# The start of a hybrid RG-LRU, attention and mixture-of-experts layer: modulation columns, norm and first projection input made in another way

## The chip, the cores and the metric

The kernel runs on one core of one Trainium2 chip, as a single launch. The metric is the device time of the whole program in microseconds; lower is better. The engines are TensorE (PE; its weight loads are listed apart as PEld), VectorE (DVE), ScalarE (ACT), GpSimd (POOL) and SyncE (SP), which issues most of the DMAs.

## The reference, cut to what matters

One layer (DEPTH is 1) for 128 context tokens and 512 latent tokens, T = 640 tokens of D = 1024 channels. All is in float32. What the change touches is the first two lines of the layer:

```
sh1, sc1, g1, sh2, sc2, g2 = silu(c) @ w_ada + b_ada      # for c_ctx and for c: two vectors of 6*1024
h = x * rsqrt(mean(x*x) + 1e-6) * norm_g[0] * (1 + sc1) + sh1
x_rnn, gate_rnn, q, k, v, gates = split(h @ w_in)         # w_in is 1024 x 7168
```

Behind that come the bidirectional RG-LRU branch, the neighbourhood attention with a learned relative-position bias `rpb` (16 heads, 15 x 31), the merge and output projections, and the mixture of 16 experts. The change also touches how `rpb` gets into the form in which the attention adds it to its scores.

## The kernel before

Activations lie with channels on the 128 partitions, so `x` is a tile `xin` of 8 channel blocks (KT = 8) by 640 tokens. A product in full precision is done as three products of rounded parts: every weight tile is split into `wHi` (rounded by ACT, L1009) and `wLo` (the remainder, by POOL, L606), and h into `hHi` and `hLo`. An output tile is made in two halves of 320 tokens, 24 products each (L711): for every block k the pairs wHi·hHi, wHi·hLo, wLo·hHi. Eighty weight tiles pass through two buffers (`wRaw`), SP loading them.

The order of all work is written out by hand, one instruction list for each engine, with semaphores between them. Before the first output tile stands a prologue:

- SP issues `cvec`, the constants, `x` as one transfer, the eight chunks of `w_ada` for shift and scale (`ada0`, 256 columns each, 1 MB each), two weight tiles, the masks and router, then 16 small transfers that spread `rpb` into the zeroed buffers `rg` (L428), and 16 that write the result to DRAM as `bias_rows` (L432). The loop of the layer then waits for these (`bias_out`) before it reads a bias tile.
- ACT squares x block by block (L1000), PE sums the squares over channels with a matrix of ones (L685), DVE and ACT turn the sum into 1/rms (L1354, L1017, L1357), DVE multiplies x by it (L1368).
- PE multiplies silu(c) as the stationary side (two columns) with the `w_ada` chunk as the moving side, 256 columns at a time (L671). The result is two rows; DVE copies them out (L1373), PE turns them into columns with small products (L677), DVE adds the bias (`mod`, L1376) and makes `amul` = norm_g·(1 + scale) (L1363).
- For every block, ACT writes hHi = xin·amul + shift, rounded, in two pieces, context and latent tokens (L1023); DVE makes the same sum unrounded in `hn` (L1387) and from it `hLo` (L1393). PE starts the first half of tile 0 block by block as `hl_ok` counts up.

POOL zeroes `rg`, makes `wLo` of tile 0, then waits for all eight blocks of hLo (`hl_ok`) before it zeroes `xpad` and `gx` and makes `wLo` of tile 1. ACT makes wHi of tile 1 (the call of `high` at the head of step 0 of the first iteration) behind its last piece of hHi. A matrix product in float32 stands in the trace as two weight loads and two matmuls; the counts of the rows are of those.

Of the kernel before, what the change touches and what calls it, by code (L numbers as in the profile page):

```python
# [18 lines left out]
F32 = mybir.dt.float32  # L19
# [3 lines left out]
ALU = mybir.AluOpType  # L23
# [3 lines left out]
P = 128  # L27
# [72 lines left out]
NPAR = 16  # L100


def build(nc, xT, cT, w_ada, w_ada_late, b_ada, norm_g, final_g, wtiles, par_in, pack, rpb, w_router, r_bias,
# [88 lines left out]
    hn = [s0(f"hn{i}", [T]) for i in range(2)]  # L192
    assert s0.at[0] <= late
    srg = region(gone)
    rg = [srg(f"rg{i}", [HEADS, 48]) for i in range(2)]
# [82 lines left out]
    def C(name):  # L278
# [9 lines left out]
    ones_ok, rg_zero, rg_in, bias_out = sem("ones_ok"), sem("rg_zero"), sem("rg_in"), sem("bias_out")  # L288
    bias_in, lw_hi, lw_lo, ada_ev = sem("bias_in"), sem("lw_hi"), sem("lw_lo"), sem("ada_ev")
    tab_zero, spill_zero = sem("tab_zero"), sem("spill_zero")  # L290
    row0_mm, row0_ok, row0_tp, xn_ok, ada_tp = (sem("row0_mm"), sem("row0_ok"), sem("row0_tp"), sem("xn_ok"),
                                                sem("ada_tp"))
    csil_ok, amul_ok = sem("csil_ok"), sem("amul_ok")
    sq_ok, ss_mm, ms_ok, rt_ok = sem("sq_ok"), sem("ss_mm"), sem("ms_ok"), sem("rt_ok")
    rstd_ok, hn_ok, hh_ok, hl_ok = sem("rstd_ok"), sem("hn_ok"), sem("hh_ok"), sem("hl_ok")
# [40 lines left out]
    biasd = nc.dram_tensor("bias_rows", (KT, P, ROWS * 96), F32, kind="Internal").ap()  # L336
# [75 lines left out]
    def _(sp):  # L412
# [23 lines left out]
        def iteration(m, q, project):
            i = 2 * m + q
            for c in range(5 if project else 4):
# [4 lines left out]
                if project:  # L443
# [220 lines left out]
    def _(pe):  # L664
# [3 lines left out]
        def ada(out, w):  # L668

            for k in range(KT):  # L670
                x = mm(out, csil[:, k, :], w[:, k, :], start=(k == 0), stop=(k == KT - 1))  # L671
            return x

        def ada_columns(first, row):

            for t in range(row.shape[1] // P):
                x = mm(PS[:, 7, bass.ds(256 + 2 * first + 2 * t, 2)], row[:, t * P:(t + 1) * P], C("ident")[0:2, 0:2],  # L677
                       start=True, stop=True)
            return x

        def sum_squares(sq, k, ok0, bank, b):

            pe.wait_ge(sq_ok, ok0 + k + 1)
            for h in range(2):
                x = mm(PS[:, bank + h, 0:HALF], ones[:], sq[b][:, h * HALF:(h + 1) * HALF],  # L685
                       start=(isinstance(k, int) and k == 0), stop=(isinstance(k, int) and k == KT - 1))
            x.then_inc(ss_mm, 1)

        pe.wait_ge(ones_ok, 1)
        for k in range(KT):  # L690
            sum_squares(sqx, k, 0, 0, k % 2)
# [10 lines left out]
        def tile_half(n, b, h, bank, xh, xl, made=None):  # L702
# [1286 lines left out]
```

## Time and profile before

| what | us |
|---|---|
| median of 3 runs | 1258.24 |
| lowest and highest of them | 1254.63, 1263.15 |
| the profiled execution, its own time | 1252.31 |
| its span, first to last instruction | 1250.7 |
| PE busy | 1133.3 (91%) |
| DVE busy | 886.6 (71%) |
| ACT busy | 674.0 (54%) |
| POOL busy | 261.6 (21%) |

The span is that of one execution taken by the profiler. The share of an engine is a mean over stages with different limits; what the change is worth has to be read from the prologue and from the first output tiles.

### The profile page before, as it was taken

What the parts mean: (1) busy time and instruction counts of PE and PEld (TensorE: products, weight loads), DVE (VectorE), ACT (ScalarE), POOL (GpSimd) and SP (SyncE); (2) the same over time, 40 slices, a digit from 0 to 9 for tenths busy, and PEclk for the clock granted to TensorE, in tenths of its full rate; (3) what the DMA queues carried; (4) which work ended last, traced back from release to release, by engine and by line L of the source; (5) the groups of instructions that cost most, each with busy time, mean ns of one, the idle gap of its engine ahead of it and who ended that gap; (6) DMA issues with size and microseconds to landing.
All of it is one profiled execution on the core that took longest, in us unless ns stands there. A gap on an engine that the chain in (4) does not pass through costs nothing.

```text
span 1250.7 us, 19842 instructions
## 1 busy us (share of the span) xinstructions
PE 1133.3 (91%) x7122; PEld 1037.4 (83%) x7122; DVE 886.6 (71%) x1224; ACT 674.0 (54%) x1015; POOL 261.6 (21%) x146
## 2 busy tenths in 40 slices
PE   5899999999999999969999999994799999999950
PEld 3499989899898989969999999994688888888840
DVE  3464866869686967766555564845589999999928
ACT  3245666575756666662222222435477788778724
POOL 0132222122122221204333332311111011110011
PEclk9989999899999989979999999997899999999985
DMA  9623712121222212113444325729699999999945
GB/s 369 162 95 105 222 39 77 56 78 39 76 68 65 79 36 81 56 34 135 138 150 148 135 101 195 246 97 321 211 353 399 424 413 413 410 422 415 391 140 204
DMA packets 70082, 237.60 MB, mean 190 GB/s; under 512 B 17888, under 2 KB 37632, under 8 KB 61696
## 3 DMA queue, kind: packets, MB, share of 16 engines
q1 hardware_dynamic: 65264, 219.36, 47.5%
q0 software_dynamic: 4752, 17.30, 4.2%
q8 instruction: 48, 0.79, 0.3%
q14 instruction: 18, 0.15, 0.0%
HBM read 212.50 MB, written 26.76 MB: 191 GB/s over the span
## 4 chain that ended last, share of the span: by engine, by line
PE 47%; DMA 3%; DVE 2%; ACT 1%; issue 1%; POOL 0%; DVEq 0%; POOLq 0%; SPq 0%; ACTq 0%
PE PS L932 23%; PE PS L711 20%; DMA h_rows<-hrow 2%; PE PS L924 1%; PE PS L809 1%; PE PS L851 1%; PE PS L945 1%; DVE xo L1888 1%; DVE xo L1890 0%; ACT hrow L1239 0%; DMA G<-slot_rows,slotI 0%; DVE yo L1900 0%; POOL wLo L606 0%; DMA hS<-h_rows,idxI 0%; DVE WgLo L1827 0%
## 5 line engine op out<-in xcount | busy, mean ns | idle before, releaser
L606 POOL TENSOR_TENSOR wLo<-wRaw,wHi 128x1024 fp32r<-128x1024 f32 x80 | 207.5, 2594 | 587.4 <-ACT wHi L1009 587.4
L711 PE MATMUL PS<-hHi,wHi 128*128 128x320 f32 x896 | 290.0, 324 | 10.6 <-issue 5.4
L711 PE MATMUL PS<-hLo,wHi 128*128 128x320 f32 x896 | 281.4, 314 | 0.0
L711 PE MATMUL PS<-hHi,wLo 128*128 128x320 f32 x896 | 281.4, 314 | 0.0
L711 PEld LDWEIGHTS PS<-hHi,wHi 128*128 128x128 f32 x896 | 173.3, 193 | 13.9 <-issue 9.0
L711 PEld LDWEIGHTS PS<-hLo,wHi 128*128 128x128 f32 x896 | 173.0, 193 | 0.0
L711 PEld LDWEIGHTS PS<-hHi,wLo 128*128 128x128 f32 x896 | 172.4, 192 | 0.0
L1009 ACT ACTIVATE wHi<-wRaw 128x1024 fp32r<-128x1024 f32 x80 | 84.1, 1051 | 58.1 <-PE PS L711 45.8
L1560 DVE SCALAR_TENSOR_TENSOR acc<-adaL,csil,acc 128x512 f32<-128x512 f32 x112 | 104.1, 986 | 10.0 <-DMA adaL<-in_w_ada_late 9.5
L1827 DVE TENSOR_TENSOR WdLo<-Wd,WdHi 128x2048 fp32r<-128x2048 f32 x34 | 76.4, 2288 | 13.4 <-ACT WdHi L1225 13.4
L1416 DVE TENSOR_TENSOR PtLo<-PS,PtHi 128x384 fp32r<-128x384 f32 (+1 forms) x80 | 40.0, 500 | 64.2 <-ACT PtHi L1044 63.4
L1827 DVE TENSOR_TENSOR WgLo<-Wg,WgHi 128x2048 fp32r<-128x2048 f32 x34 | 76.3, 2287 | 9.3 <-ACT WgHi L1225 9.3
L1827 DVE TENSOR_TENSOR WuLo<-Wu,WuHi 128x2048 fp32r<-128x2048 f32 x36 | 80.8, 2284 | 2.6 <-ACT WuHi L1225 2.5
L1107 ACT ACTIVATE Sb<-Sb,nmax 128x384 f32<-128x384 f32 (+1 forms) x80 | 45.0, 564 | 50.2 <-DVE nmax L1439 50.2
L1044 ACT ACTIVATE PtHi<-PS 128x384 fp32r<-128x384 f32 (+1 forms) x80 | 35.8, 447 | 65.6 <-PE PS L784 65.6
L1225 ACT ACTIVATE WgHi<-Wg 128x2048 fp32r<-128x2048 f32 x34 | 63.3, 1910 | 7.8 <-DMA Wg<-in_experts 7.8
L1225 ACT ACTIVATE WuHi<-Wu 128x2048 fp32r<-128x2048 f32 x36 | 66.8, 1909 | 0.0
L633 POOL COPY idxc<-idxI 128x1 int32 (+1 forms) x16 | 17.4, 1090 | 223.1 <-PE PS L924 223.1
L1225 ACT ACTIVATE WdHi<-Wd 128x2048 fp32r<-128x2048 f32 x34 | 63.0, 1906 | 0.0
L932 PE MATMUL PS<-WgHi,hSH 128*128 128x512 f32 x144 | 57.3, 398 | 4.8 <-DVE hSL L1833 4.8
L932 PE MATMUL PS<-WuHi,hSH 128*128 128x512 f32 x144 | 57.8, 402 | 0.0
L932 PE MATMUL PS<-WgLo,hSH 128*128 128x512 f32 x144 | 57.0, 396 | 0.0
(319 smaller groups left out, 2778.4 us busy)
## 6 DMA issues: line engine op xcount, KB each, us to landing
wRaw<-in_wtiles SPq DMA_DIRECT2D x80, 512.0 KB, 3.4
Wu<-in_experts SPq DMA_DIRECT2D x18, 2048.0 KB, 9.7
Wg<-in_experts SPq DMA_DIRECT2D x18, 2048.0 KB, 10.9
Wd<-in_experts SPq DMA_DIRECT2D x17, 2048.0 KB
adaL<-in_w_ada_late SPq DMA_DIRECT2D x32, 512.0 KB, 4.2
slot_rows<-Ys SPq DMA_DIRECT2D x18, 512.0 KB, 10.6
ada<-in_w_ada SPq DMA_DIRECT2D x8, 1024.0 KB, 17.7
slot_rows<-tab SPq DMA_DIRECT2D x10, 512.0 KB, 6.6
```

The costliest lines, as they stand in the source:

```text
L606: nc.gpsimd.tensor_tensor(wLo[b][:], wRaw[b][:], wHi[b][:].bitcast(F32), ALU.subtract).then_inc(w_lo, 1)
L633: seq.step(nc.gpsimd.tensor_copy(idxc[b][:], idxI[:, bass.ds(t, 1)]))
L711: r = mm(PS[:, bank, 0:HALF], w[:, k, :], x[:, k, cols], start=(k == 0 and w is wHi[b] and x is xh), stop=(k == KT - 1 and w is wLo[b]))
L809: x = mm(PS[:, bank, c:c + 1], acc[:, g, t * P:(t + 1) * P], ones[:, 0:1], start=True, stop=True)
L932: x = mm(out, lhs[l][:, k, :], rhs[r](k)[:, cols], start=(k == 0 and l == r), stop=(k == n - 1 and l == 1))
L1009: A(wHi[b][:], wRaw[b][:], ACT.Copy).then_inc(w_hi, 1)
L1044: A(PtHi[:, 0:nt, hh * P:(hh + 1) * P], PS[:, 6, 0:nt * P].rearrange("p (t q) -> p t q", q=P), ACT.Copy).then_inc(pt_hi, 1)
L1107: A(Sb[(blk + b) % 2][hh][:, 0:w], Sb[(blk + b) % 2][hh][:, 0:w], ACT.Exp, scale=-1.0, bias=nmax[hh][:], accum_out=psumr[:, hh:hh + 1]).th ...
L1225: A(W_hi[x][:, k:k + 4], Wraw[x][:, k:k + 4], ACT.Copy).then_inc(W_hi_ok[x], 1)
L1416: v.tensor_tensor(PtLo[:, 0:nt, cols], PS[:, 6, 0:nt * P].rearrange("p (t q) -> p t q", q=P), PtHi[:, 0:nt, cols].bitcast(F32), ALU.subtra ...
L1560: y = v.scalar_tensor_tensor(acc[:, g, :], w, c1, acc[:, g, :], ALU.mult, ALU.add)
L1827: y = v.tensor_tensor(W_lo[x][:, k:k + 4], Wraw[x][:, k:k + 4], W_hi[x][:, k:k + 4].bitcast(F32), ALU.subtract)
```

## The change

Six edits, all in the prologue:

1. `w_ada` chunks become the stationary side (128 columns at a time) and silu(c), two columns, the moving side. The products land as columns at once: no row copies, no turning. The scale half (chunks 4 to 7) is made first, the shift half (chunks 0 to 3) behind it, in two banks.
2. ACT still squares x, but DVE adds the squares of the eight blocks into `sxS`, and PE sums over channels once, between the two halves of edit 1.
3. ACT scales xin by `amul` in place (Copy), DVE multiplies by 1/rms half by half; the shift is added last: ACT writes hHi = xin + shift, DVE makes hLo = (xin + shift) − hHi in one instruction, the first 320 tokens of all blocks ahead of the rest. PE's second half of tile 0 now waits block by block too.
4. SP loads x as two transfers, the chunks 4 to 7, weight tile 0, the chunks 0 to 3, weight tile 1.
5. The host lays out `bias_rows`; the 32 transfers for it, the buffers `rg` and the waits on `bias_out` go.
6. POOL makes `wLo` of tile 0 behind `ada0_mm` and the zeroing of `xpad` and `gx`, and no longer waits for hLo.

```diff
-        sp.dma_start(xin[:], xT).then_inc(x_in, 16)
-        for c in range(ADA0):
+        for k, s_ in ((0, x_in), (4, x2_in)):
+            sp.dma_start(xin[:, k:k + 4], xT[:, k:k + 4]).then_inc(s_, 16)
+        for c in range(ADA0 // 2, ADA0):
             sp.dma_start(ada0[c][:], w_ada[c]).then_inc(ada0_in[c], 16)
-        for n in range(2):
-            sp.dma_start(wRaw[n][:], wtiles[n]).then_inc(raw_in[n], 16)
+        sp.dma_start(wRaw[0][:], wtiles[0]).then_inc(raw_in[0], 16)
+        for c in range(ADA0 // 2):
+            sp.dma_start(ada0[c][:], w_ada[c]).then_inc(ada0_in[c], 16)
+        sp.dma_start(wRaw[1][:], wtiles[1]).then_inc(raw_in[1], 16)
...
-        low(0, 0)
-        pool.wait_ge(hl_ok, KT)
+        pool.wait_ge(ada0_mm, 1)
         nc.gpsimd.memset(xpad[:], 0.0)
         nc.gpsimd.memset(gx[:], 0.0).then_inc(x_zero, 1)
 
+        low(0, 0)
...
-        for k in range(KT):
-            sum_squares(sqx, k, 0, 0, k % 2)
-        for r in range(ADA0 // 2 + 1):
-            if r < ADA0 // 2:
-                for c in (2 * r, 2 * r + 1):
-                    pe.wait_ge(ada0_in[c], 16)
-                    x = ada(PS[0:2, 2 + r, c % 2 * ADA:(c % 2 + 1) * ADA], ada0[c])
-                x.then_inc(row0_mm, 1)
-            if r:
-                pe.wait_ge(row0_ok, r)
-                ada_columns(4 * (r - 1), sqx[(r - 1) % 2][0:2, 0:2 * ADA]).then_inc(row0_tp, 1)
+        for half in (1, 0):
+            for c in range(half * ADA0 // 2, (half + 1) * ADA0 // 2):
+                pe.wait_ge(ada0_in[c], 16)
+                for t in range(ADA // P):
+                    n = 2 * c + t
+                    for k in range(KT):
+                        x = mm(PS[:, 6 + half, 2 * n:2 * n + 2], ada0[c][:, k, t * P:(t + 1) * P], csil[:, k, :],
+                               start=(k == 0), stop=(k == KT - 1))
+            x.then_inc(ada0_mm, 1)
+            if half:
+                pe.wait_ge(sx_ok, KT - 1)
+                for h in range(2):
+                    x = mm(PS[:, h, 0:HALF], ones[:], sxS[:, h * HALF:(h + 1) * HALF], start=True, stop=True)
+                x.then_inc(ss_mm, 1)
...
-        high(0, 0)
...
-        act.wait_ge(xn_ok, KT)
         act.wait_ge(amul_ok, 1)
         for k in range(KT):
-            scaled(hHi[:, k, :], xin[:, k, :], k, 0, 0).then_inc(hh_ok, 1)
+            for g, cols in enumerate((slice(0, NP), slice(NP, T))):
+                x = A(xin[:, k, cols], xin[:, k, cols], ACT.Copy, scale=amul[:, 0, k, g:g + 1])
+            x.then_inc(xs_ok, 1)
+        high(0, 0)
+        act.wait_ge(amul_ok, 2)
+        for h in range(2):
+            for k in range(KT):
+                act.wait_ge(xn_ok, h * KT + k + 1)
+                for g, c0, c1 in PIECES[h]:
+                    x = A(hHi[:, k, c0:c1], xin[:, k, c0:c1], ACT.Identity, bias=mod[:, k, g:g + 1])
+                x.then_inc(hh_ok, 1)
...
+        for k in range(1, KT):
+            dve.wait_ge(sq_ok, k + 1)
+            if k > 1:
+                dve.wait_ge(sx_ok, k - 1)
+            v.tensor_tensor(sxS[:], sxS[:], sqx[k % 2][:], ALU.add).then_inc(sx_ok, 1)
...
+        dve.wait_ge(ada0_mm, 1)
+        st(mod_made(1))
         seq.last()
         amuls(0).then_inc(amul_ok, 1)
+        inv_rms(1, 1, 0)
+        for h in range(2):
+            cols = slice(h * HALF, (h + 1) * HALF)
+            for k in range(KT):
+                dve.wait_ge(xs_ok, k + 1)
+                v.tensor_tensor(xin[:, k, cols], xin[:, k, cols], rstd[:, cols], ALU.mult).then_inc(xn_ok, 1)
+        dve.wait_ge(ada0_mm, 2)
+        mod_made(0).then_inc(amul_ok, 1)
+        dve.wait_ge(amul_ok, 2)
+        dve.wait_ge(xn_ok, 2 * KT)
+        for h in range(2):
+            for k in range(KT):
+                dve.wait_ge(hh_ok, h * KT + k + 1)
+                for g, c0, c1 in PIECES[h]:
+                    x = v.scalar_tensor_tensor(hLo[:, k, c0:c1], xin[:, k, c0:c1], mod[:, k, g:g + 1],
+                                               hHi[:, k, c0:c1].bitcast(F32), ALU.add, ALU.subtract)
+                x.then_inc(hl_ok, 1)
```

`PIECES` is (context tokens 0 to 128, latent 128 to 320) for the first half and (latent 320 to 640) for the second; `mod_made(half)` adds the bias to 16 columns of the bank of that half.

## Rows read from the trace of the kernel before

**Rows 1.** The page: granted PE clock in tenths, in 40 slices of the span.

```profile
PEclk9989999899999989979999999997899999999985
```

**Rows 2.** Timeline of PE: start us, duration, engine, line, instruction, count, idle before.

```profile
13.19 5.68 PE L685 MATMUL PS<-sqx,ones 128*128 128x320 f32 x13 [13.19 <-ACT sqx L1000]
22.76 1.25 PE L685 MATMUL PS<-sqx,ones 128*128 128x320 f32 x4
23.94 13.97 PE L671 MATMUL PS<-ada,csil 128*2 128x256 f32 x64
53.80 1.94 PE L677 MATMUL PS<-cst,sqx 2*128 2x2 f32 x16
58.61 0.61 PE L711 MATMUL PS<-hHi,wHi 128*128 128x320 f32 x1 [2.87 <-DVE hLo L1393]
...
74.14 0.31 PE L711 MATMUL PS<-hHi,wHi 128*128 128x320 f32 x1
```

**Rows 3.** Timeline of PE's weight loads, DVE, ACT and POOL in the prologue.

```profile
15.99 0.34 PEld L685 LDWEIGHTS PS<-sqx,ones 128*128 128x128 f32 x1 [0.20 <-issue]
16.52 0.34 PEld L685 LDWEIGHTS PS<-sqx,ones 128*128 128x128 f32 x1 [0.20 <-issue]
...
25.68 4.15 DVE L1357 RECIPROCAL acc<-acc 128x640 f32<-128x640 f32 x1 [0.80 <-ACT acc L1017]
29.86 5.97 DVE L1368 TENSOR_TENSOR xin<-xin,acc 128x640 f32<-128x640 f32 x8
...
56.28 8.83 ACT L1023 ACTIVATE hHi<-xin,mod,amul 128x128 fp32r<-128x128 f32 x16 [21.75 <-DVE amul L1363]
...
69.87 2.46 POOL L606 TENSOR_TENSOR wLo<-wRaw,wHi 128x1024 fp32r<-128x1024 f32 x1
```

**Rows 4.** The tile ada: issue of its eight transfers and their time to landing.

```profile
L418 SPq DMA_DIRECT2D ada<-in_w_ada x8: 432/452/988, 3.5 to 7.5; - x8
...
DMA to landing us min/median/max: 11.2/17.7/24.6
```

**Rows 5.** Timeline of PE: router products of 16 and 1 columns, a weight load each.

```profile
839.92 1.18 PE L851 MATMUL PS<-wrt,xa 128*128 128x16 f32 x10
...
842.07 0.60 PE L851 MATMUL PS<-wrt,xa 128*128 128x16 f32 x4
...
844.13 1.42 PE L857 MATMUL PS<-ones,sqa 128*128 128x1 f32 x6
845.41 0.88 PE L895 MATMUL PS<-cst,xa 128*128 128x128 f32 x3
```

**Rows 6.** Windows: length, PE, PEld, DVE, ACT, POOL busy, granted clock, DMA share, GB/s.

```profile
842.00:843.00 1.00, 1.00 (x11) 1.00 (x11) 0.00 (x0) 0.93 (x1) 0.00 (x0) 1.00 0.64 229
843.50:844.00 0.50, 0.50 (x4) 0.50 (x4) 0.00 (x0) 0.00 (x0) 0.00 (x0) 0.50 1.09 459
851.00:852.00 1.00, 1.00 (x11) 0.93 (x9) 0.93 (x3) 1.00 (x3) 0.95 (x2) 1.00 1.17 492
62.00:64.00 2.00, 1.60 (x6) 1.20 (x5) 1.96 (x5) 2.00 (x5) 0.00 (x0) 0.50 0.91 280
127.00:128.00 1.00, 1.00 (x6) 1.00 (x5) 0.99 (x2) 1.00 (x3) 0.65 (x1) 0.50 1.03 287
```

**Rows 7.** ACT groups by shape, first 130 us: busy us, mean ns, idle before.

```profile
L1009 ACT ACTIVATE wHi<-wRaw 128x1024 fp32r<-128x1024 f32 x9 | 9.4, 1048 | 7.8 <-DMA wRaw<-in_wtiles 7.8
...
L1000 ACT ACTIVATE sqx<-xin 128x640 f32<-128x640 f32 x8 | 5.8, 734 | 9.8 <-DMA xin<-in_xT 5.2 <-PE PS L685 4.5
```

**Rows 8.** Line L606 up to 110 us: ns min/median/max, first and last start.

```profile
L606 POOL TENSOR_TENSOR wLo<-wRaw,wHi x7: 2410/2416/3422, 34.6 to 106.8; 128x1024 fp32r<-128x1024 f32 x7
```

**Rows 9.** Timeline of SP and ACT: reload of the weight buffers, rounding of tile 2.

```profile
61.16 24.55 SPq L441 DMA_DIRECT2D wRaw<-in_wtiles x4
...
74.69 1.05 ACT L1009 ACTIVATE wHi<-wRaw 128x1024 fp32r<-128x1024 f32 x1
```

**Rows 10.** Timeline of PE: a pause in iteration 1.

```profile
125.39 0.39 PE L711 MATMUL PS<-hHi,wHi 128*128 128x320 f32 x1 [2.45 <-issue]
```

More of the change, by code:

```diff
@@ L191, in build @@
     sqx = [s0(f"sqx{i}", [T]) for i in range(2)]
-    hn = [s0(f"hn{i}", [T]) for i in range(2)]
+    sxS = s0("sxS", [T])
     assert s0.at[0] <= late
-    srg = region(gone)
-    rg = [srg(f"rg{i}", [HEADS, 48]) for i in range(2)]
     p2 = region(keep.at[0])
@@ L994, in _ @@
         A(pt2[:], pt1[:], ACT.Exp, scale=-1.0).then_inc(par_e, 1)
[L995 to L1000 removed]
         for k in range(KT):
[L1003 removed]
+            act.wait_ge(x_in if k < 4 else x2_in, 16)
+            if k >= 3:
+                act.wait_ge(sx_ok, k - 2)
+            A((sqx[k % 2] if k else sxS)[:], xin[:, k, :], ACT.Square).then_inc(sq_ok, 1)
         def high(n, b):
@@ L1017, in _ @@
         A(rstd[:], rstd[:], ACT.Sqrt).then_inc(rt_ok, 1)
-        high(0, 0)
-        def scaled(dst, buf, k, norm, n):
-            for g, cols in enumerate((slice(0, NP), slice(NP, T))):
-                x = A(dst[:, cols], buf[:, cols], ACT.Identity, scale=amul[:, norm, k, g:g + 1],
-                      bias=mod[:, 3 * norm * KT + k, g:g + 1])
-            return x
-        act.wait_ge(xn_ok, KT)
         act.wait_ge(amul_ok, 1)
         for k in range(KT):
-            scaled(hHi[:, k, :], xin[:, k, :], k, 0, 0).then_inc(hh_ok, 1)
+            for g, cols in enumerate((slice(0, NP), slice(NP, T))):
[9 more added lines that the diff above has]
+                x.then_inc(hh_ok, 1)
         def iteration(m, q, project):
@@ L1130, in iteration @@
                             wait(act, qk_mm, 2 * BLOCKS * (i - 1))
-                        if h == 0 and c == 1 and first:
-                            act.wait_ge(bias_out, 16 * 16)
                         if h == 0 and c == 2:
@@ L1378, in _ @@
+        dve.wait_ge(ada0_mm, 1)
+        st(mod_made(1))
         seq.last()
         amuls(0).then_inc(amul_ok, 1)
-        dve.wait_ge(amul_ok, 1)
-        dve.wait_ge(xn_ok, KT)
-        for k in range(KT + 1):
-            if k < KT:
-                if k >= 2:
-                    dve.wait_ge(hl_ok, k - 1)
-                for g, cols in enumerate((slice(0, NP), slice(NP, T))):
-                    x = v.tensor_scalar(hn[k % 2][:, cols], xin[:, k, cols], amul[:, 0, k, g:g + 1],
-                                        mod[:, k, g:g + 1], ALU.mult, ALU.add)
-                x.then_inc(hn_ok, 1)
-            if k >= 1:
-                dve.wait_ge(hh_ok, k)
-                dve.wait_ge(hn_ok, k)
-                v.tensor_tensor(hLo[:, k - 1, :], hn[(k - 1) % 2][:], hHi[:, k - 1, :].bitcast(F32), ALU.subtract) \
-                    .then_inc(hl_ok, 1)
+        inv_rms(1, 1, 0)
@@ L1943 @@
     par[:, :, 11:13] = columns(arr("state_lru")[0, 0]).transpose(0, 2, 1)
+    r, c, kr, w = np.ogrid[0:ROWS, 0:WIN, 0:ROWS, 0:48]
+    dc = w - c - 1
+    rows = np.where((dc >= 0) & (dc < 31), arr("rpb")[0][:, ROWS - 1 + kr - r, np.clip(dc, 0, 30)], np.float32(0.0))
+    rows = rows.reshape(KT, 2, ROWS, 2, GC, ROWS, 48).transpose(0, 3, 2, 4, 5, 1, 6).reshape(KT, P, ROWS * 96)
     pack = np.zeros((KT + 1, P, PACK), np.float32)
```

69 lines of the change are left out of this document (13 added, 56 removed).

## The prediction

> **What bounds the kernel now.** I read the page first: PE is busy 91% of the span, by the table above, and its granted clock is near full in almost every slice [rows 1]. So time is lost where PE does something other than the big products or does it slowly, and the prologue is such a place. The timeline of the start shows it: the first product of tile 0 starts at 58.61, and tile 1 starts at 74.14 [rows 2]. From there PE has no hole for tens of microseconds, and what sits around it is tied to it. So I take the start of tile 1 as the milestone: what it moves by, the end moves by.
>
> Up to 74.14 the chain is [rows 2, 3]: ones products on the squares, 13.19 to 24; `w_ada` products and turning, 23.94 to 55.74, PE never idle; mod, amul, then hHi on ACT from 56.28 and hLo on DVE, which releases PE at 58.61; tile 0 at the pace of hLo; tile 1. The weights of tile 1 are no limit: their remainder is made from 69.87 to 72.33.
>
> **The change, part by part.**
>
> *Squares on DVE.* 32 ones matmuls (16 products), 10.8 us ahead of the `w_ada` work, become 4 between its halves. Seven DVE additions of 128x640 at 0.75 us (5.97 / 8, [rows 3]) are 5.2 us, beside the 27 us of PE's first half that I work out below. No cost; without that cover it would be those 5.2.
>
> *When PE can start.* The first chunk of `w_ada` lands at 3.54 + 11.2 = 14.7 us [rows 4]. The same bytes stand ahead of it in the new order, so 14.7 again; the others follow about 2.5 us apart ((7.5 + 24.6 − 14.7) / 7), faster than PE will use them, weight tile 0 between them included.
>
> *The new columns.* 16 column tiles by 8 blocks are 128 products, so 256 weight loads with 256 matmuls of 2 columns. Old and new count differ less than it seems: 128 old matmuls at 13.97/64 = 0.218 us are 28 us [rows 2]. What one new pair takes depends on the clock, and this trace shows it at both levels. The router's products are of the same kind, a fresh 128x128 load for 16 or 1 columns: 20 of them from 839.92 to 842.07, 0.108 us each at the granted 1.0; (845.41 − 844.13)/6 = 0.213 us at 0.50, which is 1.2 GHz [rows 5, 6]. In that stretch PE and PEld were busy without a pause, and the clock still fell between 843.0 and 843.5: weight loads with few moving columns did not hold it. It rose again, by 851, under the 128-column turning products [rows 6].
>
> The new prologue starts at the low level. The first ones matmuls before show that: 0.53 us apart at 16, as the loads do [rows 3], twice the (23.94 − 22.76)/4 = 0.3 of later [rows 2]; there it took four microseconds of 320-column products to rise. The new work has 2 columns per load. I take it that the clock does not rise. The row nearest in shape says so, and in 58 to 68, where the first 24 products of tile 0, 0.267 us each for 320 columns at 1.2 GHz, were spread over 11 us, it did not rise either [rows 2, 6]. Bounds: 0.108 and 0.213; I take 0.213.
>
> First half: 14.7 + 128 × 0.213 = 42.0. Four ones matmuls at 0.53: 44.1. Second half: 71.4, with the tail of the last one 71.6. Before, the same point was 55.74. This is 15.9 later.
>
> *Rows and turning gone.* Four copies and 32 turning matmuls (4 us) go; they are inside the 55.74.
>
> *Norm.* Before, the reciprocal ended at 29.83, 5.8 after the ones sum at 24.01 [rows 2, 3]; so now from 44.1 to 49.9, the root done 4.2 earlier. ACT's 16 scaling pieces take 8.83 like the old hHi [rows 3], 46 to 55; DVE's 16 half multiplications (half of 0.75 and a little more, 0.41) follow, to 58.5. ACT rounds weight tile 0 at 55 to 56, POOL has its remainder by 59.5, behind a wait (`ada0_mm`, 42) that holds up only two memsets and this. All is hidden by PE's second half to 71.6. If PE were fast this cover would be gone: the first rival.
>
> *h.* One DVE addition less in the chain: ACT starts 0.35 after PE's end (0.54 before): 71.95. ACT writes 8 × (128 + 192) and 8 × 320 columns, 24 pieces instead of 16. Price from both sides: 16 pieces in 8.83 for 5120 columns [rows 3] at 0.83 ns each (1048 − 734 over 384, [rows 7]) leave 0.285 us a piece, so 24 × 0.285 + 4.27 = 11.1; without a scale operand, at the 0.20 of rounding and squaring [rows 7], 9.1. I take 10.2: end 82.1. DVE's one instruction in place of two keeps up, 0.5 us a block against 0.8 and 0.5. PE does tile 0 behind it and ends about 83.3. From the last column to there it is 11.7 us, against 18.4 before: this is what halves and the moved scale give back.
>
> *What is late next.* ACT rounds weight tile 1 behind its last piece: 82.1 + 1.05 = 83.2, and POOL's remainder takes 2.46 (to 3.42, [rows 3, 8]): 85.8. PE waits for it about 2.5 us. Tile 1 starts at 85.9 against 74.14: **+11.8**, with the bounds of ACT (−1.1, +0.9) and POOL (+1.0) 10.7 to 13.7.
>
> *Bias rows, SP.* 32 transfers and two waits go. They held SP to 61.16, and the reload of the first weight buffer behind them; but that tile is rounded only at 74.69, when tile 0 has released its place [rows 9]. Nothing in the chain above waited for either. So nothing; −0.5 at best, for transfers that share the DMA engines. POOL's zeroing of `rg` stood ahead of nothing that was late.
>
> Sum for the profiled execution: 1252.3 + 11.8 = 1264.1. That execution lies 0.5% under the median of the runs; for the median I forecast 1258.2 + 11.8 = **1270**.
>
> **Rivals.**
>
> *1. The clock rises in the prologue (faster).* Low for four microseconds as before, then 0.108: first half ends at 14.7 + 3.8 + 110 × 0.108 = 30.4, ones sum 31.5, second half 45.3. Then the norm decides with PE: root by 33.3, reciprocal 37.5, ACT's scaling to 42.1, DVE's second half multiplications to 46. hHi from 46.3, +10.2 + 1.05 + 2.6: tile 1 at 60.1, −14.0: 1244. For it: PE is busy without a pause, and it did rise in the old prologue. Against it: [rows 5, 6]. It decides at the point where the pairs step from 0.213 to 0.108.
> The Trainium skill ("TensorE: Matmul & The Clock Gate", Part 1, and the table at its end) says that keeping TensorE continuously busy brings the full clock; by that rule this rival is the outcome. The same page ("LDWEIGHTS") gives a 128-column load as about 107 ns without naming the clock; that too would give this rival's time, and here the trace agrees at the high level only.
>
> *2. The four ones matmuls lift the clock for a stretch.* 2.1 us of 320-column work between the halves. The fall in [rows 5] came some 3 us after the large products ended, so this would save about as much: 1266.5. Against it: half-loaded stretches did not lift it.
>
> *3. The wait for weight tile 1 costs more.* In iteration 1 a pause of 2.45 us was followed by a stretch at 0.50 [rows 6, 10]. If the pause before tile 1 does the same for about three microseconds, it costs 1.6; from the central sum to the upper bounds that makes +13.4 to +15.3: 1273.
>
> *4. The change doesn't do what it says.* Even at the high level 256 pairs at 0.108 are 27.6 us against 28 before: stationary weights buy nothing in PE time. That is no case of its own; it stands in both sums.
>
> **How the numbers follow.** A change of about 1%, 12.6 us, is the least that can be told from none. Forecast 0.64 (1266 to 1274): just at the line, 0.39 within and 0.25 slower. Rival 1 0.16: 0.10 faster, 0.06 within. Rival 2 0.06, within. Rival 3 0.14: 0.11 slower, 0.03 within. Together faster 0.10, within 0.54, slower 0.36. The runs before spread by 8.5 us, so a median may be off by 3; 1260 to 1279 holds the forecast, rivals 2 and 3, about 0.8, and leaves rival 1 out.
>
> **What would show it.** Of the changed kernel: 256 `w_ada` matmuls 0.213 us apart from 14.7 on, with the granted clock 0.50 wherever it is recorded; ones matmuls at about 42 to 44; the last column at about 71.5; 24 pieces on ACT in 9 to 11 us; ACT's wHi of tile 1 behind them and PE idle 2 to 3 us before tile 1; tile 1 at 86. Spacings of 0.108 from about 19 on, and tile 1 near 60, would prove the forecast wrong and rival 1 right. A pace of tile 0 well over 0.8 us a block would put the error at ACT's pieces. If tile 1 moves as forecast and the end does not, the milestone is wrong.

## The result: 1.4% slower, inside the range, and over the line of 1%

| | before | after |
|---|---|---|
| median of the runs, us | 1257.95 (4 runs) | 1271.37 (4 runs) |
| lowest and highest | 1254.63, 1263.15 | 1269.19, 1277.44 |
| the profiled execution's own time | 1252.31 | 1270.5 |
| its span | 1250.7 | 1268.6 |
| start of tile 1 | 74.14 | 84.43 |
| from there to the end of the span | 1176.6 | 1184.2 |

The ratio of after to before, as the runs give it, is 1.0137 [1.0086, 1.0189]; the two medians by themselves give 1.0107, and the interval reaches from under 1% to almost 2%. Forecast were 1270 and a range of 1260 to 1279; but the likeliest of the three classes (within 1%, 0.54) is not the one that came, slower by over 1% (0.36) is. An unaltered repeat in a later session gave 1.0125 [1.0088, 1.0163].

The page of the changed kernel, its granted clock in 40 slices and the two shares of PE, with the costliest new group (busy us, mean ns, idle before):

```profile
PEclk9999999999999999979999998897799999999995
PE 1148.3 (91%) x7190; PEld 1074.9 (85%) x7190; DVE 887.0 (70%) x1236; ACT 679.9 (54%) x1039; POOL 260.6 (21%) x144
L660 PE MATMUL PS<-csil,ada 128*128 128x2 f32 x256 | 54.7, 352 | 14.9 <-DMA ada<-in_w_ada 14.9
```

PE's share is 91% as before, and this says nothing about the change: PE was made to work longer, not to wait. The group's mean of 352 ns is not the pace either, because a matmul overlaps the next one. The pace is read from the timeline of the prologue (start us, duration, engine, line, instruction, count, idle before), which answers to [rows 2, 3]:

```profile
11.45 6.40 DVE L1331 TENSOR_TENSOR sxS<-sxS,sqx 128x640 f32<-128x640 f32 x7
14.92 27.44 PE L660 MATMUL PS<-csil,ada 128*128 128x2 f32 x128 [14.92 <-DMA ada<-in_w_ada]
42.22 2.48 PE L666 MATMUL PS<-sxS,ones 128*128 128x320 f32 x4
44.49 27.31 PE L660 MATMUL PS<-csil,ada 128*128 128x2 f32 x128
46.24 7.33 ACT L984 ACTIVATE xin<-xin,amul 128x128 f32<-128x128 f32 x16
50.55 8.91 DVE L1348 TENSOR_TENSOR xin<-xin,acc 128x320 f32<-128x320 f32 x16
54.60 2.50 POOL L591 TENSOR_TENSOR wLo<-wRaw,wHi 128x1024 fp32r<-128x1024 f32 x1 [10.97 <-ACT wHi L972]
71.84 0.17 DVE L1336 TENSOR_TENSOR mod<-PS,bada 128x16 f32<-128x16 f32 x1 [12.37 <-PE PS L660]
72.05 8.85 ACT L992 ACTIVATE hHi<-xin,mod 128x128 fp32r<-128x128 f32 x24 [17.53 <-DVE mod L1336]
73.77 0.60 PE L678 MATMUL PS<-hHi,wHi 128*128 128x320 f32 x1 [1.97 <-DVE hLo L1357]
80.79 1.06 ACT L972 ACTIVATE wHi<-wRaw 128x1024 fp32r<-128x1024 f32 x1
81.93 5.16 POOL L591 TENSOR_TENSOR wLo<-wRaw,wHi 128x1024 fp32r<-128x1024 f32 x2 [24.82 <-ACT wHi L972]
84.43 0.39 PE L678 MATMUL PS<-hHi,wHi 128*128 128x320 f32 x1 [1.91 <-POOL wLo L591]
```

Read it along PE. Each half of the new columns takes 27.4 us for 128 pairs, 0.214 us each, from the first to the last: the clock stayed at the low level. This is read from the pace and not from the granted clock, which says 1.00 for all of this stretch, on the page above too. The record of the clock in this execution begins only at 77.0, with a rise, and the profile shows 1.00 for whatever lies ahead of its first entry. Two windows of tile 0 show it (stretch, length, busy time of PE, PEld, DVE, ACT, POOL, granted clock, DMA share, GB/s):

```profile
74.00:76.00 2.00, 2.00 (x8) 2.00 (x9) 2.00 (x7) 2.00 (x8) 0.00 (x0) 1.00 0.00 0
78.00:80.00 2.00, 2.00 (x15) 2.00 (x15) 2.00 (x5) 2.00 (x6) 0.00 (x0) 1.00 0.00 0
```

Both say 1.00, but twice as many of the same matmuls fall into the second; their spacing steps from 0.267 us to 0.147 at 77.0. Where the record does cover 2-column products, in the kernel with dummy products below, it says 0.50 at the pace that they have here (21 and 20 in the window 20 to 24).

Everything else is inside those two stretches: the additions of squares end at 17.9, the scaling at 53.6, the half multiplications at 59.5; DVE then stands idle for 12.37 us until the last column. From 71.8 the chain is ACT's 24 pieces, wHi, POOL, and PE waits 1.91 us for it. Tile 1 is 10.3 us later than in [rows 2].

### The profile page after: what moved, and what is told of

It is laid out like the page before. It is cut to its first block, busy times and chain, and to the rows that moved or that the text cites. A ratio compares the mean times of both kernels' runs of the same rounds, so it can differ in the third digit from the quotient of the medians.

```text
span 1268.6 us, 19982 instructions
## 1 busy us (share of the span) xinstructions
PE 1148.3 (91%) x7190; PEld 1074.9 (85%) x7190; DVE 887.0 (70%) x1236; ACT 679.9 (54%) x1039; POOL 260.6 (21%) x144
## 4 chain that ended last, share of the span: by engine, by line
PE 42%; DMA 5%; DVE 4%; ACT 2%; issue 2%; POOL 0%; DVEq 0%; SPq 0%; POOLq 0%; ACTq 0%
PE PS L678 20%; PE PS L899 18%; DMA Wg<-in_experts 3%; DMA h_rows<-hrow 2%; DVE WgLo L1792 1%; PE PS L776 1%; PE PS L891 1%; PE PS L818 1%; ACT WgHi L1186 1%; DVE xo L1853 1%; DVE xo L1855 0%; ACT hrow L1200 0%; PE PS L912 0%; DMA G<-slot_rows,slotI 0%; DVE yo L1865 0%
## 5 line engine op out<-in xcount | busy, mean ns | idle before, releaser
L678 PE MATMUL PS<-hHi,wHi 128*128 128x320 f32 x896 | 286.4, 320 | 6.6 <-issue 2.5
L678 PE MATMUL PS<-hHi,wLo 128*128 128x320 f32 x896 | 278.5, 311 | 0.0
L660 PE MATMUL PS<-csil,ada 128*128 128x2 f32 x256 | 54.7, 352 | 14.9 <-DMA ada<-in_w_ada 14.9
L660 PEld LDWEIGHTS PS<-csil,ada 128*128 128x128 f32 x256 | 54.9, 333 | 15.3 <-issue 15.3
## 6 DMA issues: line engine op xcount, KB each, us to landing
Wg<-in_experts SPq DMA_DIRECT2D x18, 2048.0 KB, 10.7
slot_rows<-Ys SPq DMA_DIRECT2D x18, 512.0 KB, 10.7
ada<-in_w_ada SPq DMA_DIRECT2D x8, 1024.0 KB, 17.9
```

Source lines behind the costliest of these rows:

```text
L660: x = mm(PS[:, 6 + half, 2 * n:2 * n + 2], ada0[c][:, k, t * P:(t + 1) * P], csil[:, k, :], start=(k == 0), stop=(k == KT - 1))
L678: r = mm(PS[:, bank, 0:HALF], w[:, k, :], x[:, k, cols], start=(k == 0 and w is wHi[b] and x is xh), stop=(k == KT - 1 and w is wLo[b]))
```

## The experiments

Eight altered kernels and four repeats ran, in three sessions, beside the kernel before each time. "By the ratio" is (ratio − 1) times 1252 us, the kernel before in those sessions (1251.3 to 1253.1; 1258 for the first row's, where it is +17.2 too), and "difference" is what that has beyond the shift of tile 1.

| kernel | tile 1 starts | its shift | ratio to before | by the ratio | difference |
|---|---|---|---|---|---|
| after | 84.43 | +10.3 | 1.0137 [1.0086, 1.0189] | +17.2 | 6.9 |
| after, repeated | 84.5 | +10.4 | 1.0125 [1.0088, 1.0163] | +15.7 | 5.3 |
| 128 moving columns | 60.38 | −13.8 | 0.9924 [0.9893, 0.9955] | −9.5 | 4.3 |
| 32 moving columns | 84.65 | +10.5 | 1.0140 [1.0097, 1.0184] | +17.5 | 7.0 |
| old sides, rest of the change | 69.27 | −4.9 | 1.0022 [0.9989, 1.0055] | +2.8 | 7.7 |
| dummy products ahead | 81.12 | +7.0 | 1.0091 [1.0062, 1.0120] | +11.4 | 4.4 |
| weight tile 1 rounded early | 82.66 | +8.5 | 1.0095 [1.0065, 1.0125] | +11.9 | 3.4 |
| all remedies together | 59.84 | −14.3 | 0.9941 [0.9901, 0.9981] | −7.4 | 6.9 |
| the same, repeated | 59.72 | −14.4 | 0.9941 [0.9910, 0.9972] | −7.4 | 7.0 |
| the same, bias transfers back | 66.41 | −7.7 | 1.0006 [0.9978, 1.0035] | +0.8 | 8.5 |
| before, edit 5 alone | 74.06 | −0.1 | 1.0040 [1.0011, 1.0070] | +5.0 | 5.1 |
| the same, repeated | 76.37 | +2.2 | 1.0010 [0.9983, 1.0038] | +1.3 | −0.9 |
| before, repeated | 74.9 | +0.8 | 1.0000 [0.9979, 1.0021] | 0.0 | −0.8 |

**The changed kernel once more.** No edit.

> The changed kernel unaltered, for a second profile. Tile 1 starts at 84.4 again, 10.3 us later than in the kernel before, because nothing in the prologue depends on chance except where the clock rises in tile 0 (within 1 us). What comes behind tile 1 took 1184.2 us of the first profile (1268.6 - 84.4) against 1176.5 in the kernel before. If those 7.7 us belong to the change (rival), they come back here; if they are where the granted clock happens to fall (theory), the stretch behind tile 1 differs from 1184.2 by several us, and the median is 1266 to 1273.

Tile 1 at 84.5, again +10.4; the span of the profiled execution was 1275.6, 7 us longer than the first, with all of the difference behind tile 1 (1191.1 against 1184.2).

**The same products with 128 moving columns.** Silu(c) is broadcast, so that each weight load serves 128 columns, of which two are read:

```diff
-                        x = mm(PS[:, 6 + half, 2 * n:2 * n + 2], ada0[c][:, k, t * P:(t + 1) * P], csil[:, k, :],
+                        x = mm(PS[:, 2 + n // 4, n % 4 * P:n % 4 * P + 128].rearrange("p (r g) -> p r g", g=2),
+                               ada0[c][:, k, t * P:(t + 1) * P], csil[:, k, :].unsqueeze(1).broadcast_to([P, 64, 2]),
```

> The same 256 weight loads, but silu(c) is repeated 64 times on the moving side, so that each load is followed by 128 columns instead of 2 (the spare columns are never read). Theory (clock): the loads take 0.21 us at 1.2 GHz and 0.11 at 2.4, and 128 moving columns lift the clock as the turning products of the kernel before did, so the last column is ready at about 46 instead of 71.8, DVE and ACT become the last to finish, and tile 1 starts at 58 to 61: 24 to 26 us faster than the change, 13 to 15 faster than before, 1243 to 1247. Rival (a float32 load of 128 columns behind few columns costs 0.21 by itself, whatever the clock): the spacing stays 0.213, tile 1 stays at 84, 1268 to 1272, or later if the added columns cost.

Its timeline, columns as above:

```profile
15.10 16.94 PE L660 MATMUL PS<-csil,ada 128*128 128x128 f32 x128 [15.10 <-DMA ada<-in_w_ada]
31.89 1.24 PE L667 MATMUL PS<-sxS,ones 128*128 128x320 f32 x4
32.96 14.45 PE L660 MATMUL PS<-csil,ada 128*128 128x128 f32 x128
48.01 8.84 ACT L993 ACTIVATE hHi<-xin,mod 128x128 fp32r<-128x128 f32 x24 [5.06 <-DVE mod L1337]
60.38 0.38 PE L679 MATMUL PS<-hHi,wHi 128*128 128x320 f32 x1 [1.60 <-POOL wLo L591]
```

and one window of it, which the record of its clock covers (it begins at 20.2):

```profile
24.00:30.00 6.00, 6.00 (x57) 6.00 (x56) 0.00 (x0) 0.00 (x0) 0.00 (x0) 1.00 1.01 419
```

The second half takes 14.45 us for the same 128 weight loads, 0.113 each, at the high level, where 2 columns took 27.31. Sixty-four times the columns cost nothing, and the loads' pace doubled. That the loads cost 0.21 whatever the clock is refuted; so is the reading that `w_ada`'s transfers set the pace. Tile 1 at 60.38 is next to rival 1's 60.1, though two of its terms were off and cancelled: the last column came at 47.4 and not at 45.3, so hHi started 1.7 us later than it had it, and ACT's pieces took 8.84 and not 10.2. That the two figures agree so closely is luck; the cause that it names, the pace of the pairs, is the right one.

**The same with 32 moving columns.** The edit above, with 32 columns:

```diff
-                        x = mm(PS[:, 6 + half, 2 * n:2 * n + 2], ada0[c][:, k, t * P:(t + 1) * P], csil[:, k, :],
+                        x = mm(PS[:, 2 + n // 4, n % 4 * P:n % 4 * P + 32].rearrange("p (r g) -> p r g", g=2),
+                               ada0[c][:, k, t * P:(t + 1) * P], csil[:, k, :].unsqueeze(1).broadcast_to([P, 16, 2]),
```

> The changed kernel with 32 moving columns a load. Between the two ends already run: with 2 columns all 256 pairs took 0.213 us, with 128 the clock rose and they took 0.11. If any regular streaming is enough, tile 1 is at 60; if the router products of 16 columns in the kernel before, under which the clock fell, are the nearer case, it stays at 84. I expect 84, with 1262 to 1272.

The two halves in its timeline:

```profile
15.08 27.48 PE L660 MATMUL PS<-csil,ada 128*128 128x32 f32 x128 [15.08 <-DMA ada<-in_w_ada]
44.65 27.35 PE L660 MATMUL PS<-csil,ada 128*128 128x32 f32 x128
```

27.48 and 27.35, tile 1 at 84.65: what 2 columns gave. The clock did not rise; this too is read from the pace, since the record of the clock begins at 79.5 here.

**The clock raised ahead of the products.** 54 products with `ones` (108 matmuls) before the first chunk lands:

```diff
+        for _ in range(54):
+            mm(PS[:, 5, 0:P], ones[:], ones[:], start=True, stop=True)
         pe.wait_ge(csil_ok, 1)
```

> The changed kernel with 54 idle products of 128 columns on PE ahead of the first w_ada chunk (their output is never read), so that the clock is up when the new columns begin. Theory (2 columns a load neither raise nor hold the clock): the first pairs go at 0.11 us and the spacing returns to 0.21 within a few microseconds, as in the router stretch of the kernel before; the last column is ready 3 us earlier, tile 1 at 80 to 82, 1262 to 1269. Rival (it only lacked a start): all 256 pairs at 0.11, tile 1 at 58 to 61 like the kernel with 128 columns, 1240 to 1248.

Two rows of its timeline:

```profile
0.98 14.23 PE L653 MATMUL PS<-ones 128*128 128x128 f32 x108 [0.98 <-POOL ones L581]
15.05 24.01 PE L661 MATMUL PS<-csil,ada 128*128 128x2 f32 x128
```

and three windows of it, columns as in the windows above; here the record of the clock begins at 5.0:

```profile
15.00:18.00 3.00, 3.00 (x30) 3.00 (x29) 2.69 (x4) 2.60 (x4) 0.00 (x0) 1.00 1.00 418
18.00:20.00 2.00, 2.00 (x15) 2.00 (x14) 0.12 (x1) 0.40 (x1) 0.00 (x0) 0.66 1.02 430
20.00:24.00 4.00, 4.00 (x21) 4.00 (x20) 0.00 (x0) 0.00 (x0) 0.00 (x0) 0.50 1.03 424
```

In the first window, at 1.00, 30 of the 2-column matmuls fall into 3.00 us. Between 18 and 20 the granted clock falls to 0.50, with PE and PEld busy all of the time, and from 20 on only 21 fall into 4.00. So the level could be handed over, but these products do not keep it: the first half is 3.4 us shorter (24.01 against 27.44) and tile 1 3.3 earlier. This is the fall of [rows 5, 6] repeated on purpose.

**The old sides with the rest of the change.** Silu(c) is stationary again, with row copies and turning, in the order of the new chunks:

```diff
+        def ada(out, w):
+            for k in range(KT):
+                x = mm(out, csil[:, k, :], w[:, k, :], start=(k == 0), stop=(k == KT - 1))
+            return x
...
+        row_copy(0)
+        row_copy(1)
...
+            row_copy(2 + h)
```

> Of the change only the product's sides are put back: silu(c) stationary, 256 columns of w_ada moving, rows copied out and turned; squares on VectorE, the halves, scale ahead of shift and the bias rows of the host stay. Theory: 128 matmuls at 0.218 with the clock up from about 19 on, so rows end near 47, columns near 50, tile 1 at 62 to 64: 1246 to 1250, faster than the kernel before by the 10 to 12 us that the other edits are worth, and 20 us faster than the change. Rival (the other edits brought the loss, the columns are neutral): 1265 to 1272.

PE in its timeline:

```profile
14.88 15.81 PE L657 MATMUL PS<-ada,csil 128*2 128x256 f32 x64 [14.88 <-DMA ada<-in_w_ada]
39.58 1.34 PE L677 MATMUL PS<-sxS,ones 128*128 128x320 f32 x4
50.96 1.05 PE L671 MATMUL PS<-cst,sqx 2*128 2x2 f32 x8 [3.04 <-DVE sqx L1356]
54.78 1.86 PE L671 MATMUL PS<-cst,sqx 2*128 2x2 f32 x8 [2.77 <-DVE sqx L1356]
69.27 0.39 PE L689 MATMUL PS<-hHi,wHi 128*128 128x320 f32 x1 [1.41 <-POOL wLo L592]
```

Tile 1 came at 69.27 and the time at 1254.5, both later than I expected: I had put two row copies behind DVE's norm work, and PE waited 3.04 and 2.77 us for them. It is still 15.2 us earlier than with the new sides, and 4.9 earlier than before. So edit 1 is the one that costs, and edits 2 to 6 shorten the prologue by 4.9 even with my two waits in them.

**Weight tile 1 rounded early.** ACT rounds it before it scales h, so POOL can make its remainder while the columns are made:

```diff
         high(0, 0)
+        high(1, 1)
...
-                    high(5 * i + c + 1, (q + c + 1) % 2)
+                    if not (first and s == 0):
+                        high(5 * i + c + 1, (q + c + 1) % 2)
```

> The changed kernel with one call moved: ACT rounds weight tile 1 right behind weight tile 0, while it waits for the shift, instead of behind the last piece of hHi. If PE's 1.9 us in front of tile 1 are the wait for POOL's remainder, tile 1 starts at 82.4 to 82.7 and the time falls by about 2, which is within what medians can tell; the trace decides. If it is the eviction or hLo that ends last, tile 1 stays at 84.4.

Tile 1 and DVE's subtraction just ahead of it, in its timeline:

```profile
82.66 0.42 PE L678 MATMUL PS<-hHi,wHi 128*128 128x320 f32 x1 [0.23 <-ACT xpad L1089]
82.30 0.69 DVE L1426 TENSOR_TENSOR lwLo<-pk,lwHi 128x512 fp32r<-128x512 f32 x1 [0.77 <-ACT lwHi L1048]
```

The wait of 1.91 us became one of 0.23, for an eviction, and tile 1 starts 1.8 earlier. The term "PE waits for weight tile 1" was real and of this size.

**Edit 5 alone.** Before, with the host's bias rows and without `rg`, the 32 transfers and the waits on `bias_out`.

```diff
-        sp.wait_ge(rg_zero, 2)
-        for qc in range(WIN):
-            g, c8 = qc // GC, qc % GC
-            sp.dma_start(rg[g][c8:c8 + GC * 14 + 1:GC, :, qc + 1:qc + 32], rpb).then_inc(rg_in, 16)
...
```

> The kernel before with edit 5 alone: bias rows laid out by the host, the 32 small transfers, the two zeroings and the waits gone. Theory: nothing in the chain to tile 1 waited for them, tile 1 stays at 74.1 and the time at 1254 to 1262. Rival (they slowed the first weight tiles or the later stages): tile 1 or the total moves by 3 us or more, earlier.

1.0040 [1.0011, 1.0070], though tile 1 did not move (74.06). So it ran again, and so did the kernel before, against itself:

> Edit 5 alone again, in more rounds: the first time it came out at 1.004 (1.001 to 1.007), which neither its tile 1 (74.1) nor its profiled stretch behind tile 1 (1176.5, as before) explains. If edit 5 costs some 5 us behind the prologue, 1.004 comes back; if it was chance, 0.998 to 1.002.

> The kernel before unaltered, timed against itself, for a second profile and for what the comparison does with no change. The three kernels with the host's bias rows whose tile 1 is known came out 4 to 8 us slower than the move of tile 1 says, edit 5 alone 0.4% slower. If that is a cost of edit 5, the ratio here is 1.000 within its interval and the stretch behind tile 1 is 1176 us again; if it is chance of single executions, the stretch behind tile 1 differs from 1176 by some microseconds and the ratio shows how far two samples of one kernel stand apart.

1.0010 [0.9983, 1.0038] and 1.0000 [0.9979, 1.0021]. The first is the repeat of edit 5, the second the kernel before against itself. The 0.4% did not come back; the two intervals of edit 5 overlap between 1.001 and 1.004, so it gains nothing by itself, and a cost of a few tenths of a percent is not excluded. In the repeat tile 1 came at 76.37: the 32 ones matmuls took 11.93 us there, 10.53 in the first execution. So the old prologue varies by about 2 us of itself.

**All remedies.** 128 columns, weight tile 1 early, and the ones sum moved from between the halves to after the second chunk, with DVE's 1/rms put ahead of the scale columns, so that DVE's norm starts sooner:

```diff
+                if c == ADA0 // 2 + 2:
+                    pe.wait_ge(sx_ok, KT - 1)
+                    for h in range(2):
+                        x = mm(PS[:, h, 0:HALF], ones[:], sxS[:, h * HALF:(h + 1) * HALF], start=True, stop=True)
+                    x.then_inc(ss_mm, 1)
...
+        high(1, 1)
```

> 128 moving columns, weight tile 1 rounded early, and the sum over channels on PE behind the sixth chunk instead of the eighth, with 1/rms ahead of the scale columns on VectorE. In the kernel with 128 columns the last shift column is ready at 47.4 and 48.0 starts hHi; here ACT's and DVE's norm work ends before that, so only the wait for weight tile 1 goes: tile 1 at 57.5 to 59, 1.5 to 3 us earlier than 60.4; time 1 to 3 us under the kernel with 128 columns, 0.990 to 0.994 of the kernel before if the stretch behind tile 1 stays 4 us longer than before's as in the four kernels run so far, 0.986 if not.

The last columns, the half multiplications, POOL, hHi and tile 1 in its timeline:

```profile
25.75 21.60 PE L665 MATMUL PS<-csil,ada 128*128 128x128 f32 x192
40.96 8.01 DVE L1352 TENSOR_TENSOR xin<-xin,acc 128x320 f32<-128x320 f32 x9 [0.41 <-ACT xin L985]
41.96 5.06 POOL L591 TENSOR_TENSOR wLo<-wRaw,wHi 128x1024 fp32r<-128x1024 f32 x2 [7.63 <-ACT wHi L973]
49.09 8.84 ACT L994 ACTIVATE hHi<-xin,mod 128x128 fp32r<-128x128 f32 x24 [6.27 <-DVE mod L1339]
59.84 0.41 PE L679 MATMUL PS<-hHi,wHi 128*128 128x320 f32 x1 [0.21 <-ACT xpad L1090]
```

A miss: 0.5 us earlier than with 128 columns alone, where more was expected. The last column is there at about 47.3, but ACT starts hHi only at 49.09, because DVE is at its half multiplications until 48.9: POOL's two remainders ran from 41.96 to 47.0 beside them, and two of the multiplications took 2.6 us each instead of 0.48; before that DVE had waited 4.0 us in all for ACT's scaling. What was taken from one wait came back as another. The repeat:

> The same kernel with the host's rows, beside the one without, on one chip: 0.992 to 0.995 as before (0.9941).

1244.73 us, ratio 0.9941 [0.9910, 0.9972], the first again. This kernel and the one with 128 columns alone (0.9924 [0.9893, 0.9955]) beat both kernels: 0.6 to 0.8% under before, about 2% under after. Between the two of them the runs don't decide.

**The bias transfers put back into the short prologue.** The last kernel with edit 5 undone:

```diff
+        sp.wait_ge(rg_zero, 2)
+        for qc in range(WIN):
+            g, c8 = qc // GC, qc % GC
+            sp.dma_start(rg[g][c8:c8 + GC * 14 + 1:GC, :, qc + 1:qc + 32], rpb).then_inc(rg_in, 16)
...
```

> The best version so far (128 moving columns, early weight tile 1, early channel sum) with edit 5 undone: the 32 transfers on SP, the zeroings and the waits are back. If edit 5 is what makes the stretch behind tile 1 some 5 us longer in the kernels with it, this one is 4 to 6 us faster than the same kernel with the host's rows: ratio 0.989 to 0.990. If not, the two are equal, or this one is up to 2 us slower, since ACT now waits for the rows at tile 2, near 64 us.

SP's queue (SPq), ACT and PE in its timeline:

```profile
46.47 14.35 SPq L436 DMA_DIRECT2D bias_rows<-rg  x16
60.86 1.02 SPq L469 DMA_DIRECT2D pk<-in_pack  x1
65.31 0.63 ACT L1068 ACTIVATE lwHi<-pk 128x512 fp32r<-128x512 f32 x1 [8.05 <-DMA pk<-in_pack]
66.41 0.64 PE L698 MATMUL PS<-hHi,wHi 128*128 128x320 f32 x1 [6.29 <-ACT xpad L1109]
```

The expectation was wrong. The transfers hold SP until 60.86 as in [rows 9]; behind them stands the load of `pk`, whose rounding ACT does ahead of its evictions. ACT waits 8.05 us for it, and PE 6.29 for ACT. Tile 1 is 6.7 us later than without them, the time 6.8 us longer (1251.54 against 1244.73, run together). So edit 5 is worth nothing where tile 1 starts at 74, and 7 us where it could start at 60: what hid the transfers was the slow prologue. The new prologue with tile 1 at 84 was not run with the transfers in it.

## Where the rest of the time went

By the table, tile 1 moved by 10.3 us and the time by 16 to 17. The ten rows of the table with the new prologue, whichever sides, lie 3.4 to 8.5 us above their own shift (mean 6.1); the three with the old one −0.9 to 5.1. The stages show where, in the profiled executions (before, after, after repeated, all remedies repeated):

| stage | before | after | again | remedies |
|---|---|---|---|---|
| attention iterations | 483.6 | 479.7 | 485.4 | 485.1 |
| merge | 215.3 | 217.6 | 217.6 | 217.5 |
| output projection | 66.5 | 73.5 | 73.5 | 73.6 |
| router | 43.1 | 44.1 | 44.5 | 45.0 |
| experts | 316.5 | 318.1 | 317.3 | 317.2 |
| end | 51.6 | 51.2 | 52.8 | 51.3 |

No instruction of these stages was touched. The largest item is the output projection. Its 73.5 is no fixed price of the new prologue: over all fourteen profiled executions this stage took 66.4 to 66.5 us where no low-clock time fell into it (before, its repeat, and the first execution of all remedies), 69.5 to 70.1 with 7 to 8 us of it, and 72.6 to 73.6 with 14 to 16. In that stage the same matmuls of the same shape are shown by line (count, ns min/median/max, first and last start, forms), of the kernel before:

```profile
L711 PE MATMUL PS<-mHi,wHi x128: 309/309/394, 773.0 to 839.5; 128*128 128x320 f32 x128
```

and of the changed kernel:

```profile
L678 PE MATMUL PS<-mHi,wHi x128: 306/309/615, 781.7 to 855.2; 128*128 128x320 f32 x128
```

The median is 309 in both, the longest 394 and 615. A window over most of the stage, before:

```profile
772.00:840.00 68.00, 67.96 (x491) 67.86 (x490) 48.04 (x66) 26.38 (x53) 19.57 (x9) 1.00 0.47 156
```

and two windows after:

```profile
780.00:860.00 80.00, 79.96 (x523) 79.86 (x522) 45.20 (x68) 28.70 (x56) 18.26 (x9) 0.89 0.45 145
800.00:805.00 5.00, 5.00 (x25) 5.00 (x25) 2.97 (x4) 1.78 (x3) 2.36 (x1) 0.57 0.86 303
```

PE is busy all the time in both; in the second its granted clock is 0.57 for a while around 802. That is no wait that a shorter chain could remove: the clock fell while PE worked without a pause. What PE did just before is in its timeline, of the changed kernel:

```profile
798.24 1.18 PE L818 MATMUL PS<-wrt,xa 128*128 128x16 f32 x10
799.47 2.53 PE L776 MATMUL PS<-ones,acc 128*128 128x1 f32 x16
```

and the same products in the kernel before, where the clock stayed at 1.00:

```profile
787.19 1.18 PE L851 MATMUL PS<-wrt,xa 128*128 128x16 f32 x10
788.41 1.95 PE L809 MATMUL PS<-ones,acc 128*128 128x1 f32 x16
```

The fall, at 800.7, lies inside a block of 26 products of 16 and 1 columns with a weight load each, the kind of [rows 5]. It is so throughout: in the merge and the output projection of the fourteen executions the clock falls 33 times, each time inside such a block of 16 to 32 products or at most 2.2 us behind its end. The same block can pass without a fall in another execution, as at 788 above; what decides that, no run here shows, and no experiment altered these blocks. As far as the traces go, then, the low-clock time that begins in these two untouched stages comes behind the same kind of product as the new `w_ada` products.

For each profiled execution I added up the time at the low level from tile 1 to 1150 us, and took half of it off the time behind tile 1:

```
                         low us   behind tile 1   behind - low/2
before                    75.1       1176.6          1139.0
before, repeated          78.5       1180.6          1141.3
edit 5 alone              68.3       1176.5          1142.4
edit 5 alone, repeated    75.1       1179.7          1142.2
after                     81.9       1184.2          1143.2
after, repeated           99.0       1191.1          1141.6
128 columns               71.7       1179.4          1143.6
32 columns                78.5       1181.0          1141.7
old sides                 81.9       1182.9          1141.9
dummy products            75.1       1181.6          1144.1
weight tile 1 early       92.2       1185.9          1139.8
all remedies              85.3       1182.6          1139.9
the same, repeated        99.0       1189.7          1140.2
bias transfers back      102.3       1192.2          1141.0
```

The last column lies between 1139 and 1144 in all fourteen, with means of 1141.3 (old prologue, four) and 1141.7 (new one, ten): the work behind tile 1 is the same within these few us. The low time averages 74.3 us against 86.7, and half the difference is 6.2 us, next to the 6.1 of above. So the missing part is low-clock time far from the change. Whether edits 2, 3, 4 and 6, which those ten share, bring it, and which of them, is open: single executions of one kernel differ by 17 us of low time (81.9 and 99.0), three of the ten (71.7, 75.1, 78.5) lie within the range of the four old ones, and no experiment took these edits apart. Edit 5 alone does not bring it: it has 68 and 75.

## Why the prediction held, step by step

- **Products stay at the low level, 0.213 us a pair:** right, 0.214. First half 42.0 forecast, 42.4 measured; last column 71.6 forecast, 71.8 measured. Choosing the row nearest in shape, [rows 5], over "PE is busy without a pause" decided the case. The rule of the Trainium skill ("TensorE: Matmul & The Clock Gate", Part 1) that continuous work brings the full clock would have given 60 for tile 1 and a faster kernel; here PE was busy for 57 us on end and stayed low, and with the dummy products it fell. The measurement decides. The rule does hold for the 128-column form.
- **The same page of the Trainium skill ("LDWEIGHTS") has P / 1.2 ns for a load of P columns**, which makes an estimate of 107 ns for 128: it agrees at the high level (0.108, [rows 5]; 0.113 with 128 columns) and is half of what the low one takes (0.214).
- **Norm and squares hidden:** right; DVE idles 12.37 us before the last column. Two sizes in it were off and cost nothing for that reason: ACT's scaling took 7.33 us for 8.83, DVE's half multiplications 8.91 for 6.6. Where PE was made fast this cover went, as said: with 128 columns the last column is there at 47.4 and hHi starts at 48.01, with all remedies at 47.35 and 49.09, behind DVE's multiplications.
- **ACT's 24 pieces, 10.2 us (9.1 to 11.1):** mis-sized, and outside my bounds: 8.85. I priced a piece by one with both operands from memory, or by rounding, and took the middle. The rows show that the number of operands from memory decides: 128-column pieces took 478 ns before with scale and bias, 386 after with bias alone and 385 with scale alone; at 0.83 ns a column that is 0.285 and 0.19 us a piece, and 24 × 0.19 + 4.27 is 8.8. The Trainium skill ("ScalarE: Activation LUTs", What ACT_TABLE_LOAD costs) has this: each operand from memory adds about 93 ns. The trace agrees, 92.
- **PE waits about 2.5 us for weight tile 1:** 1.91. Rounding early removed it and gave 1.8.
- **Sum to tile 1, +11.8 (10.7 to 13.7):** +10.3, just under the lower bound. Of the 1.5 us, 1.35 are ACT's term; the rest is small change, such as 83.2 + 2.46, which is 85.7 and was carried on as 85.8 and 85.9. PE's wait is no term of this sum, since the chain runs over ACT and POOL.
- **Edit 5 nothing:** right for the change (alone 1.0010 and 1.0040), and the reason was right too: its cover. What that cover was worth I did not price: 7 us in a short prologue.
- **"What it moves by, the end moves by":** this is the step that failed. The end moved by 13.4 by medians and 16 to 17 by ratios. It is true of the work (1139 to 1144) and not of the time, since how much of that work runs at the low level is not the same. The forecast put tile 1 1.5 us too late and left out 3 to 7 us behind it; the two partly cancelled, and so much of the nearness of 1270 to 1271.37 is luck.
- **Rivals.** 1, the clock rises: did not occur; built on purpose it gave its 60.1 (60.38), but −9.5 us instead of −14. 2, ones matmuls lift the clock: no, the second half kept 0.213. 3, a pause before tile 1 lowers the clock: not seen; behind the pause of 1.91 us the granted clock stays at 1.00 until 179, and the added low time arises hundreds of us later. Its 1273 is near the result for a reason it didn't name. 4, stationary weights buy nothing in PE time: shown by the 128-column kernel, 31.4 us for 256 pairs even mostly at the high level, against 28 for the old sides.

## What to carry to other kernels

Before turning the sides of a small product, price its weight loads at the clock that this kind of work gets, read from a stretch of the same shape, not at the clock of the big products; where the loads are the cost anyway, wider moving data may be free and lift the clock, as 128 columns did here (27.3 to 14.5 us). An edit that "costs nothing" because something hides it has a price that appears when the cover goes (the bias transfers: 0, then 7 us), so name and price the cover. And when the work behind a milestone is unchanged but its time isn't, count the time at the low clock before looking for a wait, and look at which products PE had just before each fall.

## What the runs showed of the hardware that was not expected

- Loads and 2- or 32-column products, with PE and PEld busy without a pause, do not raise the clock (27.44, 27.48 us a half), and 2-column ones do not keep it once it is high (1.00 to 18, 0.50 from 20 on). In the merge and the output projection each of 33 falls comes in or at most 2.2 us behind a block of 16 to 32 products of 16 or 1 columns, PE being busy 5.00 of 5.00 us around the one at 800.7.
- The profile shows a granted clock of 1.00 for any time ahead of the first entry in its record, whatever the level: in the changed kernel that is all of the prologue up to 77.0, at half the pace.
- POOL can hold up a DVE instruction for as long as one of its own takes. DVE's half multiplications, both inputs in SBUF, and POOL's remainder at the same time (ns min/median/max), in the changed kernel:

```profile
L1348 DVE TENSOR_TENSOR xin<-xin,acc x16: 478/485/2639, 50.6 to 59.0; 128x320 f32<-128x320 f32 x16
```

  The median is 0.485, and one takes 2.64, when POOL's remainder of 2.50 runs beside it; in the kernel with all remedies two take that long (from 42.17 and 44.74), one for each of POOL's two remainders, and this is the larger part of the delay of its hHi. DVE's subtraction `lwLo` takes 2.36 us beside POOL in the changed kernel and 0.69 with POOL idle. The Trainium skill ("SBUF — State Buffer", Who interferes with whom) has it as a lock: a VectorE instruction with two inputs in SBUF waits for a GpSimd one that reads SBUF; the trace agrees.
- Two executions of the same kernel, the changed one, differ by 6.9 us behind tile 1 (1184.2 and 1191.1) with identical instructions. Half the difference of their low time (81.9 and 99.0) is 8.5, and without it 1143.2 and 1141.6 are left.
